# A transformer kernel with a reordered beginning and four local reorderings

## What was changed

- The beginning: the vectors are loaded in two parts, x in four, the first chunk in two halves, and the first four chunks in another order (first halves of two tiles, then second halves). TensorE starts with tile after tile of x. The squares of x are taken four tiles at a time, later than the splits, and summed in VectorE adds of four tiles. The eight matmuls of 128x384 for the bias table, and the copies behind them, become one matmul of 8x384 and a copy, whose rows are spread by DMA. The eight output tiles use more banks, constants for later stages are loaded later, and GpSimd waits for the first head's keys between two of its window steps.
- Casts ahead of the third norm: ScalarE casts the first chunk of the stage `outa` before its last gate of `glu`, and three more before it takes part in the norm.
- The last product's fourth tile goes to bank 3, and TensorE doesn't wait for bank 1 ahead of it.
- The result's channel weights are multiplied on ScalarE as each tile of x becomes final; VectorE then multiplies by the norm in five instructions, and the result is stored in five parts, the last two of half the size.
- 5-tap convolution: `scaled`, which takes the product out of its bank, stands ahead of the low half's split (`split(..., 2k + 1)`), not behind it.

The core of the diff:

```diff
+STORES = ((0, 4), (4, 8), (8, 12), (12, 14), (14, 16))
...
+        pin_bank = [bank[n] for n in (0, 1, 7, 3, 4, 5, 0, 1)]
...
-            half = 8 * TOK
-            sp.dma_start(vec[:, :], io["vecs"]).then_inc(sem("vec_in"), 16)
-            sp.dma_start(x[:, 0:half], io["x_tok"][:, 0:half]).then_inc(sem("x_in"), 16)
-            sp.dma_start(raw[0][:, :], io["w_p"][0][:, 0:CW]).then_inc(sem("raw_in0"), 16)
-            sp.dma_start(x[:, half:2 * half], io["x_tok"][:, half:2 * half]).then_inc(sem("x_in2"), 16)
+            def x_part(q):
+                part = slice(q * 4 * TOK, (q + 1) * 4 * TOK)
+                sp.dma_start(x[:, part], io["x_tok"][:, part]).then_inc(sem(f"x_in{q}"), 16)
...
-            for j in range(1, RING):
-                load("pin", 0, j, io["w_p"], 2, j // 2, (j % 2) * CW, CW)
-            for t, name in ((ident, "c_ident"), (trif, "c_tri"), (cmask, "c_cmask"), (corr, "c_corr"),
-                            (onehot, "c_onehot")):
-                sp.dma_start(t[:, :], io[name]).then_inc(sem("consts_in"), 16)
-            for n in range(2):
-                sp.dma_start(poolw[n][:, :], io["w_pool"][n]).then_inc(sem("poolw_in"), 16)
-            with sp.Fori(1, 4) as i:
-                for j in range(4):
-                    load("pin", i, j, io["w_p"], 2, j // 2, (j % 2) * CW, CW)
-            stream("qkv", io["w_qkv"], 6, 2)
+            def pin_load(n):
+                load("pin", n // 4, n % 4, io["w_p"], 2, *((n % 2, n // 2 * CW) if n < 4 else
+                                                           (n // 2 % 2, n % 2 * CW)), CW)
+
+            sp.dma_start(vec[:, 0:NFIRST], io["vecs"][:, 0:NFIRST]).then_inc(sem("vec_in"), 16)
+            sp.dma_start(raw[0][:, 0:CW // 2], io["w_p"][0][:, 0:CW // 2]).then_inc(sem("raw_first"), 16)
+            x_part(0)
+            sp.dma_start(raw[0][:, CW // 2:CW], io["w_p"][0][:, CW // 2:CW]).then_inc(sem("raw_in0"), 16)
+            for n in range(1, 4):
+                x_part(n)
+                pin_load(n)
+            sp.dma_start(onehot[0:33, :], io["c_onehot"][0:33, :]).then_inc(sem("onehot_in"), 16)
+            for n in range(4, 10):
+                pin_load(n)
+            sp.dma_start(ident[:, :], io["c_ident"]).then_inc(sem("consts_in"), 16)
+            sp.dma_start(corr[:, :], io["c_corr"]).then_inc(sem("consts_in"), 16)
+            for n in range(10, 16):
+                pin_load(n)
+            for n in range(4):
+                for j in range(12):
+                    load("qkv", n, j, io["w_qkv"], 6, j // 2, (j % 2) * CW, CW)
+                if n == 0:
+                    sp.dma_start(vec[:, NFIRST:NVEC], io["vecs"][:, NFIRST:NVEC]).then_inc(sem("vec_in2"), 16)
+                if n == 1:
+                    for m in range(2):
+                        sp.dma_start(poolw[m][:, :], io["w_pool"][m]).then_inc(sem("poolw_in"), 16)
+                if n == 2:
+                    sp.dma_start(tri[:, :].bitcast(F32), io["c_tri"]).then_inc(sem("mask_in"), 16)
+                    sp.dma_start(cmask[:, :], io["c_cmask"]).then_inc(sem("mask_in"), 16)
...
-            pool.wait_ge(sem("brow_ready"), HEADS)
-            G.dma_start(brows[:, :], btab[:, :]).then_inc(sem("brow_out"), 16)
+            pool.wait_ge(sem("brow_ready"), 1)
+            G.dma_start(brow[:, :], browt[0:HEADS, :]).then_inc(sem("brow_out"), 16)
             gch.mark(G.memset(p3(pa, 0, 8, 0, META), 0.0))
-            pool.wait_ge(sem("const_made"), 1)
+            pool.wait_ge(sem("brow_out"), 16)
+            G.dma_start(brows[:, :], brow.rearrange("h n -> (h n)").unsqueeze(0).to_broadcast([P, HEADS * 384])
+                        ).then_inc(sem("brows_out"), 16)
             gch.mark(G.memset(p3(pb, 2, 8, 0, META, 2), 0.0))
-            pool.wait_ge(sem("brow_out"), 16)
+            pool.wait_ge(sem("brows_out"), 16)
             bt = btab[:, :].rearrange("p (h n) -> p h n", h=HEADS)
...
+            pool.wait_ge(sem("qkn_ready"), 1)
...
+            def gained(i, k):
+                A.activation(tok(result, k, i, 2, 0, SEQ, SEQ), tok(x, k, i, 2, META, SEQ), ACT.Identity,
+                             scale=vcol("g_final", k, i, 2)).then_inc(sem("gained"), 1)
...
                             square(tok(x, k, i, 2, 0, TOK), k, i * 2 + (16 * ph + k))
+                            if phase == "naout":
+                                gained(i, k)
...
+            def scaled_hi(q):
+                act.wait_ge(sem(f"x_in{q}"), 16)
+                for n in range(4 * q, 4 * q + 4):
+                    A.activation(xh[:, n * TOK:n * TOK + TOK], x[:, n * TOK:n * TOK + TOK], ACT.Identity,
+                                 scale=vcol("g_attn", n)).then_inc(sem("xh_ready"), 1)
+
+            def squares(q):
+                m = 4 * (q % 2) * TOK
+                A.activation(xsq[q // 2][:, m:m + 4 * TOK], x[:, 4 * q * TOK:4 * (q + 1) * TOK],
+                             ACT.Square).then_inc(sem("sq_done"), 4)
+
+            act.wait_ge(sem("raw_first"), 16)
+            A.copy(whi[0][:, 0:CW // 2], raw[0][:, 0:CW // 2]).then_inc(sem("hi_first"), 1)
+            act.wait_ge(sem("vec_in"), 16)
+            scaled_hi(0)
+            act.wait_ge(sem("raw_in0"), 16)
+            A.copy(whi[0][:, CW // 2:CW], raw[0][:, CW // 2:CW]).then_inc(sem("hi_done"), 1)
+            for q in range(1, 4):
+                scaled_hi(q)
+                first_hi(q)
+            split("pin", 0, 1)
+            squares(0)
+            squares(1)
+            split("pin", 0, 2)
+            squares(2)
+            squares(3)
+            split("pin", 0, 3)
+            split("pin", 1, 0)
+            split("pin", 1, 1)
             norm(0)
...
+            split("outa", 0, 0)
             evacuated("glu", 7, 5)
             gate(pez, zt[:, :], ACT.Sigmoid, "ezb_ready")
             table(EXP_LN)
 
 
+            for c in range(1, 4):
+                split("outa", 0, c)
             norm(3)
             ch.end()
...
+                gained(n // 2, n % 2)
...
-            pe.wait_ge(sem("xs_ready"), 8)
-            stream_x("pin", 0, 0, META, SEQ)
-            pe.wait_ge(sem("xs_ready"), 16)
-            stream_x("pin", 0, 1, META, SEQ)
-            pe.wait_ge(sem("acc_done"), 2 + 16)
-            norm(0)
-            stream_x("pin", 0, 2, META, SEQ)
-            pe.wait_ge(sem("vec_in"), 16)
-            pe.wait_ge(sem("consts_in"), 16 * 5)
-            for h in range(HEADS):
-                if h == 4:
-                    stream_x("pin", 0, 3, META, SEQ)
-                if h >= 4:
-                    pe.wait_ge(sem("brow_ready"), h - 3)
-                T.matmul(bank[3 + h % 4][:, 0:384], vcol("rel", h, rows=33).to_broadcast([33, P]),
-                         onehot[0:33, :], start=True, stop=True).then_inc(sem("brow_done"), 1)
-            with pe.Fori(1, 4) as i:
-                for j in range(4):
-                    stream_x("pin", i, j, META, SEQ)
+            def pin_product(j, n, kts, done=True):
+                product("pin", j // 4, j % 4, n % 2, xh, xl, kts, TOK, META, SEQ, kts[0] == 0, kts[-1] == 15,
+                        pin_bank[n], done)
+
+            pe.wait_ge(sem("lo_first"), 1)
+            for kt in range(8):
+                pe.wait_ge(sem("xs_ready"), kt + 1)
+                if kt < 4:
+                    wh, wl = whi[0][:, kt * P:kt * P + P], wlo[0][:, kt * P:kt * P + P]
+                    o = kt * TOK + META
+                    T.matmul(bank[0][:, 0:SEQ], wh, xh[:, o:o + SEQ], start=kt == 0, stop=False)
+                    T.matmul(bank[0][:, 0:SEQ], wh, xl[:, o:o + SEQ], start=False, stop=False)
+                    T.matmul(bank[0][:, 0:SEQ], wl, xh[:, o:o + SEQ], start=False, stop=False)
+                else:
+                    pin_product(0, 0, (kt,), kt == 7)
+            pin_product(1, 1, range(8))
+            for j in (2, 3):
+                for kt in range(8, 16):
+                    pe.wait_ge(sem("xs_ready"), kt + 1)
+                    pin_product(j, j - 2, (kt,), kt == 15)
+            pe.wait_ge(sem("onehot_in"), 16)
+            o_ = VECS["rel"][0]
+            T.matmul(bank[6][0:HEADS, 0:384], vec[0:33, o_:o_ + HEADS], onehot[0:33, :], start=True,
+                     stop=True).then_inc(sem("brow_done"), 1)
+            for n in range(2, 8):
+                if n == 4:
+                    pe.wait_ge(sem("acc_done"), 2 + 16)
+                    norm(0)
+                if n >= 6:
+                    pe.wait_ge(sem("bank_free"), n - 3)
+                for j in (2 * n, 2 * n + 1):
+                    pin_product(j, n, ktiles(j))
+            pe.wait_ge(sem("consts_in"), 16 * 2)
...
-                        bank[2] if n_tile == 2 else None, done)
+                        {2: bank[2], 3: bank[3]}.get(n_tile), done)
...
-            pe.wait_ge(sem("bank_free"), tile("naout", 1, 1) + 1)
             projecting(6, 3, range(8), start=True)
             projecting(7, 3, range(8, 16), stop=True)
             for j in range(4):
```

(148 more changed lines are left out.)

## The program it belongs to

```python
# first block
h = rmsnorm(x) * g_attn
q, k, v, p = split(h @ w_in)                   # 8 heads of 128, and 8 tiles for pooling
y = softmax(norm(q) @ norm(k).T + bias(rel_bias)) @ v      # two windows of 128 keys
x = x + concat(y, pool(p)) @ w_out
x = x + (silu(conv3(u)) * conv3(v)) @ w_down   # u, v = rmsnorm(x) @ w_up
# second block, even layer
u = rmsnorm(concat(meta, x))
z_a, xs, B, C, dt, z_b, glu_v, glu_g = split(u @ e_w_in)
y_a = rmsnorm(ssd(silu(conv5(xs, B, C)), dt) * silu(z_a))
y_b = silu(layernorm(conv31(glu_v * sigmoid(glu_g)))) * silu(z_b)
h = h + concat(y_a, y_b) @ e_w_out
# second block, odd layer
q, k, v, z = split(rmsnorm(h) @ o_w_in)
h = h + (neighbourhood_attention(q, k, v, rpb) * silu(z)) @ o_w_out
out = rmsnorm(h) * g_final
```

## The kernel as it stood

| what | us or share |
|---|---|
| time, median of three runs (lowest to highest) | 2548.99 (2548.77 to 2549.07) |
| the profiled execution's own time, its span | 2548.33, 2546.5 |
| TensorE matmul busy (PE) | 2470.7 (97%) |
| VectorE busy (DVE) | 1845.9 (72%) |
| ScalarE busy (ACT) | 1159.9 (46%) |
| GpSimd busy (POOL) | 595.4 (23%) |
| mean of HBM transfers | 173 GB/s |
| granted TensorE clock, mean of the span | 0.991 |

### One profiled run, no edit

How to read it: one execution, slowest core, us unless ns; L and a number is a source line. 1 busy time by engine, 2 the same in 40 slices (tenths; PEclk the granted TensorE clock), 3 DMA queues, 4 the chain that set the end, 5 groups by cost and what they waited for, 6 DMA issues and landing times.

```text
span 2546.5 us, 54292 instructions
## 1 busy us (share of the span) xinstructions
PE 2470.7 (97%) x18686; PEld 2348.4 (92%) x18686; DVE 1845.9 (72%) x3319; ACT 1159.9 (46%) x1643; POOL 595.4 (23%) x347
## 2 busy tenths in 40 slices
PE   6999999999999999999999999999999999999997
PEld 6999899999999888899987799999899999999976
DVE  5777877777777655577789978888772567666656
ACT  4344444444444444444456543333443444444442
POOL 0400000000000000002037747777777201001100
PEclk9999999999999999999999999999999999999999
DMA  7554655555555666656554545556455655555543
GB/s 262 158 157 143 187 183 189 183 188 182 182 189 186 203 189 188 194 169 199 174 168 139 154 133 173 173 173 189 149 164 172 186 161 164 171 158 164 165 141 128
DMA packets 158750, 441.28 MB, mean 173 GB/s; under 512 B 39248, under 2 KB 53968, under 8 KB 158304
## 3 DMA queue, kind: packets, MB, share of 16 engines
q1 hardware_dynamic: 155536, 428.34, 54.7%
q0 software_dynamic: 3152, 12.13, 1.6%
HBM read 436.67 MB, written 11.08 MB: 176 GB/s over the span
## 4 chain that ended last, share of the span: by engine, by line
PE 67%; DVE 11%; POOL 10%; issue 7%; ACT 3%; DVEq 1%; DMA 0%; ACTq 0%; POOLq 0%; SPq 0%
PE bank L965 15%; PE bank L967 15%; PE bank L966 15%; PE bank L960 11%; POOL wlo L520 10%; PE bank L961 6%; DVE wlo L1350 4%; DVE c L1722 2%; PE bank L1267 1%; DVE eb L1813 1%; ACT c L747 1%; PE bank L1248 1%; ACT whi L564 1%; DVE pad L1361 0%; PE bank L963 0%
## 5 line engine op out<-in xcount | busy, mean ns | idle before, releaser
L965 PE MATMUL bank<-xhl,whi 128*128 128x256 f32 (+1 forms) x4496 | 1294.0, 288 | 26.0 <-DVE wlo L1420 20.3
L966 PE MATMUL bank<-xhl,whi 128*128 128x256 f32 (+1 forms) x4496 | 1284.0, 286 | 0.0
L967 PE MATMUL bank<-xhl,wlo 128*128 128x256 f32 (+1 forms) x4496 | 1283.3, 285 | 0.0
L564 ACT CAST whi<-raw 128x1024 fp32r<-128x1024 f32 x785 | 809.5, 1044 | 626.9 <-PE bank L967 501.3
L1350 DVE TENSOR_TENSOR wlo<-raw,whi 128x1024 fp32r<-128x1024 f32 x625 | 764.1, 1236 | 210.2 <-ACT whi L564 205.6
L965 PEld LDWEIGHTS bank<-xhl,whi 128*128 128x128 f32 x4496 | 852.2, 190 | 40.2 <-issue 30.1
L967 PEld LDWEIGHTS bank<-xhl,wlo 128*128 128x128 f32 x4496 | 852.1, 190 | 0.0
L966 PEld LDWEIGHTS bank<-xhl,whi 128*128 128x128 f32 x4496 | 849.4, 189 | 0.9 <-issue 0.2
L520 POOL TENSOR_TENSOR wlo<-raw,whi 128x1024 fp32r<-128x1024 f32 x160 | 384.0, 2409 | 137.6 <-ACT whi L564 137.6
L960 PE MATMUL bank<-fhl,whi 128*128 128x512 f32 x928 | 329.2, 398 | 0.0
L961 PE MATMUL bank<-fhl,wlo 128*128 128x256 f32 x960 | 264.4, 281 | 0.0
(11 more groups left out here) (286 smaller groups left out, 2565.3 us busy)
## 6 DMA issues: line engine op xcount, KB each, us to landing
raw<-w_up SPq DMA_DIRECT2D x176, 512.0 KB, 4.3
raw<-w_na SPq DMA_DIRECT2D x128, 512.0 KB, 3.8
raw<-w_glu SPq DMA_DIRECT2D x96, 512.0 KB, 3.7
raw<-w_down SPq DMA_DIRECT2D x80, 512.0 KB, 4.0
raw<-w_xbc SPq DMA_DIRECT2D x64, 512.0 KB, 4.4
raw<-w_qkv SPq DMA_DIRECT2D x48, 512.0 KB, 3.8
raw<-w_mix SPq DMA_DIRECT2D x32, 512.0 KB, 4.2
raw<-w_za SPq DMA_DIRECT2D x32, 512.0 KB, 3.9
```

The costliest lines, as they stand in the source:

```text
L564: A.copy(whi[s][:, :], raw[s][:, :]).then_inc(sem("hi_done"), 1)
L965: T.matmul(out, wh, mh[:, o:o + n], start=head, stop=False)
L966: T.matmul(out, wh, ml[:, o:o + n], start=False, stop=False)
L967: ins = T.matmul(out, wl, mh[:, o:o + n], start=False, stop=last)
```

## Expected

TensorE, busy for 97% of the span, was taken to bound the kernel. Terms of 19, 7.5, 3.5, 1.5, 2 and 1.5 us sum to 35 us, giving 2514 us, range 2504 to 2524.

## On the chip

The kernel now needs 1.7% less time.

The changed kernel took 2506.52 us (median of four runs, 2503.67 to 2508.29), beside 2549.03 us of the kernel before: a ratio of 0.9831 with a 95% interval of 0.9814 to 0.9848, or some 42.5 us less. The profiled execution has a span of 2505.6 us, 40.9 us less than before.

A forecast was written before the change was run, and what follows sets the result against it.

The forecast's parts named there:

- The beginning: Start of the kernel: first matmul at about 6.5 us, not 18.4, fourth chunk ending near 22 us; 19 us won, 16 to 22.
- The remaining twelve chunks are unchanged: First stage, behind the first four chunks: the other twelve run as before, so the beginning's gain counts as 19 us.
- GpSimd's later window steps: GpSimd's window steps, run later than before: perhaps 1.5 us won.
- Third norm: Seam at the third norm: TensorE's 6.2 us wait for a GpSimd low half and a 0.86 clock; 7.5 of 9 us back.
- 5-tap stage: 5-tap convolution: evacuating first lets ScalarE's first tap run beside the split; 3.5 us won of 7 us lost.
- A wait of 3.8 us for a bank: Last product: TensorE's wait for a bank goes, but the next chunks' casts follow the same chain; 1.5 us won.
- The end: Result tiles on VectorE, ten taking 3.96 us: wider instructions and a smaller last store give 2 us.
- The way to the other side: 5-tap stage: split behind the evacuation holds TensorE 1.2 us in each of 32 tiles, 38 us in all, ending at 2552 us.

## Looking back

### Why the prediction was right, and where it was off

The main cause of the 42.5 us is time in which TensorE had stood still, or run at a lower clock behind a stop, and in which it now works. In the profiles, which are 40.9 us apart, the time that it is not busy falls from 75.8 us (2546.5 less 2470.7) to 49.8 us (2505.6 less 2455.8), 26.0 us less; the lists of its waits say 24.9 us (63.1 and 38.2). Its busy time falls by the other 14.9 us. Of these some 4.6 us are the bias matmuls (two groups of 2.77 us are now one of 0.9 us). The rest, some 10 us, is an estimate of what the higher clock gave back; the mean granted clocks of the two spans, 0.991 and 0.996, allow 10 to 15 us.

Four parts were put back one at a time. The differences of the ratios are worth 19.6 us for the whole beginning, 8.7 us for the order in the 5-tap stage, 6.4 us for the casts at the third norm and 0.8 us for the bank, 35.5 of 43 us by the same measure. The changes at the end and the swishes were not run alone.

The largest part is the new beginning: with the old one put back and the rest of the change kept, the kernel took 2525.95 us, 0.9908 of the time before against 0.9831 (16.5 us in the profiled spans). The prediction gave 19 us to the beginning and 1.5 us to GpSimd's later steps, near that sum, but by other steps.

- *The beginning: first matmul at 6.5 us, fourth chunk done near 22 us.* The first came at 7.8 us, 1.3 us late, the second at 22.5 us. Behind the bias matmul the kernel was 18.8 us ahead (23.4 against 42.2 us), as forecast. This step held.
- *"The remaining twelve chunks are unchanged."* This is the step that failed. The first norm was placed so that ScalarE stood 8.35 us idle for it with four casts behind, and TensorE stopped 2.6 us and then ran at a lower clock: 19 matmuls in 6 us where 51 to 53 fit. The first head's sum of squares, the landmark behind this stage, was 14.1 us early, not 19. With the norm moved one chunk earlier the stop went and it came another 4.3 us earlier, 18.4 us in all: the prediction had counted the work of the twelve chunks, not the order in which ScalarE and VectorE reach their splits.
- *GpSimd's later window steps, 1.5 us.* Undersized. Between the first and the last head 4.5 us were won, and without the one wait that holds GpSimd back 3.6 us of them were lost again: two of VectorE's steps for the first key took 3.25 us in place of 1.16 us, TensorE waited 3.4 us for the key, and its clock was 0.72 over the 6 us around that wait.
- *Third norm: 7.5 us back of some 9 us lost behind a wait of 6.2 us.* The mechanism was right and the size low. With the four casts put back behind the norm the 6.2 us wait returned, the clock fell to 0.72 over 12 us, and the span grew by 8.1 us. The stretch from the last similarity to the first attention values won 11.0 us. The prediction left out a second group of waits in it, 2.4 us, which also went and didn't return with the casts. The new order of the swishes is the likely cause, but it was not run alone.
- *5-tap stage: 3.5 us back of 7 us lost.* The mechanism was right and the term half of what it measured. A tile took VectorE 6.65 us, of which 0.95 us were a wait for ScalarE's first tap, and TensorE needs 6.05 us a tile (48 matmuls at 0.126 us). Without the wait 5.7 us are left, under TensorE's pace, so there was no ground for halving the term. The stage and the one behind it became 7.5 us shorter up to the last similarity, and with the old order put back they were as long as before the change (352.7 against 345.2 us).
- *A wait of 3.8 us for a bank, in the last product: 1.5 us.* The stretch won 3.8 us. The chain of casts did put short waits in its place, of 2.1 us in all, as foreseen; but none is over 0.9 us and the clock stays at 1.00, where it had been 0.63 in the 8 us around and behind the end of the old wait. Putting the bank back cost 3.0 us in the trace; in the timed runs, 1.7 us longer, it can't be told from nothing.
- *The end: 2 us.* The stretch won 1.1 us. VectorE's whole result fell from 6.42 us for sixteen tiles, of which the prediction's row shows ten, to 4.70 us; but from the result's end to the end of the span it is 3.6 us, not 3.0.
- *The way to the other side: TensorE held by a split's 1.2 us in each tile of the 5-tap stage.* It didn't come: TensorE runs 161 matmuls in 20 us there.

That the time came inside the range owes something to luck. In the traces four terms were too low by 12.8 us together (GpSimd 3.0, third norm 3.5, 5-tap 4.0, bank 2.3), two were too high by 5.8 us (beginning 4.9, end 0.9), and the first block lost 1.1 us that was not foreseen; so the sum is off by 5.9 us. Two of the low terms, those of the 5-tap stage and the bank, counted only a part of a loss that the removed stop gave back whole or nearly so.

### What to carry to other kernels

Price a stop of the busiest engine by the work it misses in the windows around it (matmuls done against matmuls that fit), not by its idle time: here 6.2 us of wait cost 8 to 9 us in the traces, and three waits of at most 0.9 us left the clock at 1.00. What comes on top of the idle time can differ from one execution to the next, so a difference of 2 or 3 us between two profiles isn't yet the change's doing: look whether the clock behind the same stop differs. Where engines work ahead in order, a short step that must wait for another engine holds every cast queued behind it, so let the casts pass ahead of norms, and look for the same pattern where a change puts a norm in a new place. After a beginning is shortened, look at the next stop behind it: here 4.3 us of the gain were left there in the trace, and moving one norm fetched them.

### What the runs showed of the hardware

TensorE's granted clock often fell behind a stop: to a mean of 0.78 over 6 us around the end of one of 2.6 us, and 0.72 over 12 us with one of 6.2 us. In the slow stretch the matmuls started 0.21 us apart, against 0.12 us at the whole clock, so the level is 1.2 and not 2.4 GHz. Behind the three stops of at most 0.9 us in the last product it stayed at 1.00. The Trainium skill ("TensorE: Matmul & The Clock Gate", "What's actually happening") tells of a gate that sets the clock by how busy the engine has lately been; these records agree.

The same stop does not always bring the lower clock. Here are the 8 us right behind the 2.6 us wait ahead of the first head, in the changed kernel and in the run with the last product's fourth tile put back in its old bank, which has the same beginning, and then those behind a wait of 3.4 us at the end of the state-space stage, in the changed kernel and in the run with the 5-tap stage's old order put back:

```profile
40.70:48.70 8.00, 7.98 (x54) 7.98 (x55) 5.88 (x7) 1.53 (x2) 1.84 (x2) 0.79 0.87 264
```

```profile
40.90:48.90 8.00, 8.00 (x68) 8.00 (x69) 5.80 (x8) 2.10 (x2) 1.83 (x2) 1.00 0.79 237
```

```profile
1458.70:1466.70 8.00, 7.97 (x41) 6.83 (x42) 3.35 (x10) 3.55 (x5) 1.03 (x1) 0.63 0.16 58
```

```profile
1466.10:1474.10 8.00, 8.00 (x63) 7.49 (x64) 3.43 (x11) 4.21 (x6) 2.40 (x2) 1.00 0.15 58
```

The first pair differs by 14 matmuls, some 1.6 us, and the second by 22, some 2.8 us. Behind the second stop the run with the old beginning had 1.00 too, and the kernel before 0.79. Up to the first stop both kernels of the first pair run the same steps, so no edit explains that difference; what decides between the two clocks is not shown.

VectorE's two splits beside GpSimd's first steps, in order of time, VectorE first, in the changed kernel:

```profile
63.65 7.75 DVE L1414 TENSOR_TENSOR wlo<-raw,whi 128x1024 fp32r<-128x1024 f32 x2 [0.81 <-ACT whi L590]
...
63.02 3.60 POOL L466 TENSOR_TENSOR pa<-praw 128x2048 f32<-128x2048 f32 x1 [17.86 <-DVE praw L1485]
66.69 3.62 POOL L466 TENSOR_TENSOR pb<-pa 128x1536 f32<-128x1536 f32 x1
```

The two take 7.75 us, where a split alone takes 1.23 us; they end at 71.40 us, 1.1 us behind the end of GpSimd's second step. The Trainium skill ("SBUF — State Buffer", "SBUF: two separate sides") says that a VectorE operation with two inputs from this memory and a GpSimd operation that reads it exclude each other for a whole instruction. The rows agree with it: each split is as long as one of GpSimd's steps and a little more. GpSimd itself is busy for only 24% of the span; but where its later steps ran beside VectorE's work for the first key, TensorE waited for it, and holding them back won 3.6 us.
